# Up product of the channel sub-layer: a third pair's first two products ahead, six raw weight slots, another bank order, and other order of sums

**Trace summary.** The page is one execution under the profiler, slowest core; times in us unless marked ns, Lnnn a source line. Parts: engine busy times, 40 slices in busy tenths (PEclk is TensorE's granted clock), DMA queues, the critical chain, the costliest instruction groups (busy, mean ns, idle before and its releaser), DMA issues. The chain is left out here.

```text
span 2659.6 us, 35247 instructions
## 1 busy us (share of the span) xinstructions
PE 2581.3 (97%) x12624; PEld 2160.0 (81%) x12624; DVE 1874.8 (70%) x2063; ACT 1189.5 (45%) x2096; POOL 1311.8 (49%) x811
## 2 busy tenths in 40 slices
PE   8999999999999999899999999999998999999997
PEld 7888888888888888788888777878886888888886
DVE  7666477778777777787877666654358788677567
ACT  5533144444444444666676454442244222244443
POOL 4232255554555555488878723454501766534224
PEclk9999999999999999999999999999999999999999
DMA  4635443434334342466766744433341444376674
GB/s 177 200 143 187 149 140 95 135 95 132 106 102 129 95 135 90 139 192 204 212 194 191 246 149 151 154 134 123 127 143 48 157 164 159 140 244 210 213 243 143
DMA packets 208107, 411.52 MB, mean 155 GB/s; under 512 B 19648, under 2 KB 100160, under 8 KB 207936
## 3 DMA queue, kind: packets, MB, share of 16 engines
q1 hardware_dynamic: 207936, 409.27, 46.6%
HBM read 289.01 MB, written 120.19 MB: 154 GB/s over the span
## 5 line engine op out<-in xcount | busy, mean ns | idle before, releaser
L1517 POOL TENSOR_TENSOR sb_beta<-sb_beta,sb_rest 128x128 f32<-128x128 f32 (+7 forms) x128 | 164.2, 1283 | 355.2 <-DVE sb_rest L1577 355.2
L1341 PE MATMUL sb_psg<-uh,sb_wl 128*128 128x512 f32 x768 | 309.3, 403 | 0.0
L1341 PE MATMUL sb_psg<-ul,sb_wh 128*128 128x512 f32 x768 | 303.7, 396 | 0.0
L1341 PE MATMUL sb_psg<-uh,sb_wh 128*128 128x512 f32 x768 | 303.1, 395 | 0.0
L3385 PE MATMUL ff_ps<-ff_mh,ff_total 128*128 128x512 f32 x896 | 277.9, 391 | 6.6 <-DVE ff_total L3888 6.6
L1577 DVE TENSOR_TENSOR_SCAN sb_rest<-sb_rest,sb_begins 128x128 f32<-128x128 f32 (+7 forms) x128 | 196.8, 1537 | 102.5 <-ACT sb_rest L1456 101.7
L3385 PEld LDWEIGHTS ff_ps<-ff_mh,ff_total 128*128 128x128 f32 x896 | 169.0, 189 | 43.1 <-issue 7.8
L2530 PE MATMUL first_ps<-uh,mg_wh 128*128 128x512 f32 x480 | 192.6, 401 | 5.6 <-DVE ul L2735 4.9
L2530 PE MATMUL first_ps<-uh,mg_wl 128*128 128x512 f32 x480 | 187.9, 391 | 0.0
L2530 PE MATMUL first_ps<-ul,mg_wh 128*128 128x512 f32 x480 | 187.7, 391 | 0.0
L3385 PE MATMUL ff_ps<-ff_ml,ff_total 128*128 128x512 f32 x448 | 175.0, 391 | 0.0
(11 more groups left out here) (449 smaller groups left out, 7237.4 us busy)
## 6 DMA issues: line engine op xcount, KB each, us to landing
sb_w<-in_w_in SPq DMA_DIRECT2D x48, 512.0 KB, 4.8
scratch_proj<-sb_out SPq DMA_DIRECT2D x48, 512.0 KB, 2.9
ff_w<-in_w_down SPq DMA_DIRECT2D x96, 256.0 KB, 3.5
sb_k<-scratch_qk SPq DMA_DIRECT2D x64, 256.0 KB, 6.1
ssd_arow<-scratch_decay SPq DMA_DIRECT2D x32, 512.0 KB, 5.6
mg_gate<-scratch_proj SPq DMA_DIRECT2D x32, 512.0 KB, 3.5
ff_w<-in_w_up SPq DMA_DIRECT2D x32, 512.0 KB, 3.8
mg_w<-in_w_branch SPq DMA_DIRECT2D x30, 512.0 KB, 4.4
```

Source lines behind the costliest of these rows:

```text
L1341: last = nc.tensor.matmul(ps_g[:, h], l[:, s, k], r[:, k, h * HALF:(h + 1) * HALF], start=(k == 0 and j == 0), stop=(k == KB - 1 and j == 2))
L1517: nc.gpsimd.tensor_tensor(beta[:, i % 3, 0:cols], beta[:, i % 3, 0:cols], rest[:, i % 3, 0:cols], ALU.mult).then_inc(weighted, 1)
```

**Old kernel.**

| what | value |
|---|---|
| time, median of 3 runs | 2658.1 us (2653.93 to 2658.68) |
| the profiled execution's own time | 2661.36 us |
| its span | 2659.6 us |
| TensorE matmul (PE) busy | 2581.3 us, 97% |
| VectorE (DVE) busy | 1874.8 us, 70% |
| ScalarE (ACT) busy | 1189.5 us, 45% |
| GpSimd (POOL) busy | 1311.8 us, 49% |
| PE busy from 2031 to 2057 us | 16.57 of 26 us |
| DVE busy from 2031 to 2057 us | 24.60 of 26 us |
| PE busy from 2057 to 2340 us | 283 of 283 us |

**Task.**

```python
h = h + rms_norm(mix, norm_mix_post[layer])          # h: 1024 tokens x 1024
u = rms_norm(h, norm_mlp_pre[layer])
ff = jnp.square(jax.nn.relu(u @ w_up[layer])) @ w_down[layer]   # w_up: 1024 x 4096, w_down: 4096 x 1024
h = h + rms_norm(ff, norm_mlp_post[layer])
```

**Change tried.** Products 1 and 2 of pair 2 run right behind those of pairs 0 and 1, ahead of product 5 of pair 0; for that, pair 2's front is rounded and split earlier on ScalarE and VectorE, and its product 1 is copied within pair 0's round. Raw weights get three more slots in a new tile, so that six items are loaded ahead. Banks are dealt out in another order, with other waits of TensorE. On GpSimd the sums of f of pair 0 come before the weight sums of pair 2 instead of behind them. The number of operations of each kind is the same. Cut to its core (waits of products 1, 4, 6 changed likewise):

```diff
-    EARLY = [(p, c) for p in (1, 2) for c in range(2)] + [(p, c) for c in range(2) for p in (5, 6, 7, 4, 3)]
-    SEQUENCE = EARLY + [(p, c) for c in range(2, PAIRS) for p in PRODUCTS]
-    BANKS = (0, 1, 4, 5, 6, 7, 2, 3)
-    BANK_OF = {at: BANKS[n % len(BANKS)] for n, at in enumerate(SEQUENCE)}
+    AHEAD = 3
+    EARLY = [(1, 0), (1, 1), (2, 0), (2, 1), (1, 2), (2, 2)] + [(p, c) for c in range(AHEAD) for p in (5, 6, 7, 4, 3)]
+    SEQUENCE = EARLY + [(p, c) for c in range(AHEAD, PAIRS) for p in PRODUCTS]
+    FIRST_BANKS, BANKS = (0, 1, 4, 5, 6, 7, 2, 3, 0, 1, 4, 5, 6), (2, 3, 0, 1, 4, 7, 5, 6)
...
-        return (KB + n) % RAW
+        return (2, 0, 1, 3, 4, 5)[n % (2 * RAW)]
...
-            if 1 <= t <= RAW:
+            if 1 <= t <= 2 * RAW:
                 load_item(t - 1)
-        load_item(3)
         for c in range(PAIRS):
-            for n in (2 * c + 4, 2 * c + 5):
+            for n in (2 * c + 2 * RAW, 2 * c + 2 * RAW + 1):
...
             if c == 1:
+                pool.wait_ge(summed_up, 4)
                 pool.wait_ge(t4_split, TB // 2)
...
         for c in range(1, PAIRS):
             first_weight_sums(c)
             last_weight_sums(c)
-            if c >= 2:
+            if c == 1:
+                f_sums(0)
+            if c >= 3:
                 f_sums(c - 2)
...
         def p5(c):
             pe.wait_ge(back_split[S1], c + 1)
-            if c:
+            if c == 1:
+                pe.wait_ge(c11_made, 2)
+            if c in (2, 3):
+                pe.wait_ge(c21_made, c - 1)
+            if c > 3:
                 pe.wait_ge(p1_copied, c)
...
         def p7(c):
             pe.wait_ge(back_split[S3], c + 1)
+            if c == 0:
+                pe.wait_ge(p1_copied, 1)
             if c == 1:
-                pe.wait_ge(c11_made, 2)
-            if c:
+                pe.wait_ge(c22_made, 1)
+                pe.wait_ge(u4_made, 1)
+            if c == 2:
+                pe.wait_ge(c11_made, 3)
+            if c > 2:
                 pe.wait_ge(u2_made, c)
...
         p2(1)
-        pe.wait_ge(m_scaled, TB)
+        p1(2)
+        p2(2)
         pe.wait_ge(gained, TB)
         for c in range(PAIRS):
-            if c >= 2:
+            if c >= AHEAD:
                 p1(c)
...
         root_of_h(TB - 1)
+        round_front(2)
         copy_p1(0)
...
             for which in (S1, S2, S3, A22, S4):
+                if c == 0 and which == S3:
+                    copy_p1(2)
                 if more:
                     round_back(which, c + 1)
...
         first_pair_sum(S1)
+        rest_of_front(2)
         scale_turned(7)
...
         for c in range(PAIRS):
             more = c + 1 < PAIRS
-            if c + 2 < PAIRS:
+            if AHEAD <= c + 2 < PAIRS:
                 rest_of_front(c + 2)
```

More of the change, by code:

```diff
@@ L2861, in layout @@
         by_name |= {"gains": sb("gains", [P, KB], F32), "mstats": sb("mstats", [P, 6, TB], F32),
-                    "stats": sb("stats", [P, 5, TB], F32)}
+                    "stats": sb("stats", [P, 5, TB], F32), "more": sb("more", [P, RAW, D], F32)}
         return by_name
@@ L2869, in mix_and_mlp @@
     kept = layout(ctx, "", F32R)
-    vh, vl, mh, ml, raw, square = (kept[n] for n in ("vh", "vl", "mh", "ml", "w", "sq"))
+    vh, vl, mh, ml, raw, more_raw, square = (kept[n] for n in ("vh", "vl", "mh", "ml", "w", "more", "sq"))
     gains, m_stats, stats = (kept[n] for n in ("gains", "mstats", "stats"))
@@ L2898, in mix_and_mlp @@
     PRODUCTS = (1, 5, 2, 6, 7, 4, 3)
-    EARLY = [(p, c) for p in (1, 2) for c in range(2)] + [(p, c) for c in range(2) for p in (5, 6, 7, 4, 3)]
-    SEQUENCE = EARLY + [(p, c) for c in range(2, PAIRS) for p in PRODUCTS]
-    BANKS = (0, 1, 4, 5, 6, 7, 2, 3)
-    BANK_OF = {at: BANKS[n % len(BANKS)] for n, at in enumerate(SEQUENCE)}
-    DOWN_PS = ((0, 1, 5, 6), (4, 7, 2, 3))
+    AHEAD = 3
+    EARLY = [(1, 0), (1, 1), (2, 0), (2, 1), (1, 2), (2, 2)] + [(p, c) for c in range(AHEAD) for p in (5, 6, 7, 4, 3)]
+    SEQUENCE = EARLY + [(p, c) for c in range(AHEAD, PAIRS) for p in PRODUCTS]
+    FIRST_BANKS, BANKS = (0, 1, 4, 5, 6, 7, 2, 3, 0, 1, 4, 5, 6), (2, 3, 0, 1, 4, 7, 5, 6)
+    BANK_OF = {at: FIRST_BANKS[n] if n < len(FIRST_BANKS) else BANKS[(n - len(FIRST_BANKS)) % len(BANKS)]
+               for n, at in enumerate(SEQUENCE)}
+    DOWN_PS = ((1, 4, 5, 6), (7, 2, 3, 0))
     GROUP_OF = {1: 0, 6: 0, 7: 0, 4: 0, 5: 1, 3: 1, 2: 1}
@@ L2934, in mix_and_mlp @@
     gains_loaded = sem("gains")
-    w_loaded, tile_loaded = [sem(f"wld{s}") for s in range(RAW)], [sem(f"tld{s}") for s in range(T_SLOTS)]
+    w_loaded, tile_loaded = [sem(f"wld{s}") for s in range(2 * RAW)], [sem(f"tld{s}") for s in range(T_SLOTS)]
     o_hi, o_split, m_hi, m_split = (sem(n) for n in ("ohi", "osplit", "mhi", "msplit"))
@@ L2974, in raw_slot, with raw_item @@
     def raw_slot(n):
-        return (KB + n) % RAW
+        return (2, 0, 1, 3, 4, 5)[n % (2 * RAW)]
     def raw_loads(n):
-        return (KB + n) // RAW + 1
+        return (2, 3, 3, 0, 0, 0)[n % (2 * RAW)] + n // (2 * RAW) + 1
+    def raw_item(n):
+        s = raw_slot(n)
+        return raw[:, s] if s < RAW else more_raw[:, s - RAW]
     def quarter_of(n, k_half):
-        return raw[:, raw_slot(n), k_half * HALF:(k_half + 1) * HALF]
+        return raw_item(n)[:, k_half * HALF:(k_half + 1) * HALF]
     def by_token(flat):
@@ L3055, in raw_free @@
         def raw_free(n):
+            before = n - 2 * RAW
             if n < RAW:
                 sp.wait_ge(o_split, KB - RAW + n + 1)
[L3058 to L3065, removed]
+            elif before >= 0:
+                sp.wait_ge(summed_up, 4 * (before // 2 + 1))
+                if before % 2:
+                    sp.wait_ge(back_split[A22], before // 2 + 1)
+                else:
+                    sp.wait_ge(front_split, before // 2 + 1)
         def load_item(n):
             raw_free(n)
-            sp.dma_start(raw[:, raw_slot(n)], w_up[n]).then_inc(w_loaded[raw_slot(n)], 16)
+            sp.dma_start(raw_item(n), w_up[n]).then_inc(w_loaded[raw_slot(n)], 16)
         def store_lower(c):
@@ L3298, in p1 @@
             pe.wait_ge(front_split, c + 1)
-            if c >= 2:
+            if c == 2:
+                pe.wait_ge(m_scaled, TB)
+            if c == 3:
+                pe.wait_ge(u3_made, 2)
+            if c > 3:
                 pe.wait_ge(c12_made, c - 1)
@@ L3309, in p2 @@
         def p2(c):
-            if c >= 2:
+            if c == 3:
+                pe.wait_ge(c12_made, 2)
+            if c > 3:
                 pe.wait_ge(c22_made, c)
@@ L3316, in p6 @@
             pe.wait_ge(back_split[S2], c + 1)
-            if c:
+            if c == 1:
+                pe.wait_ge(p1_copied, 3)
+            if c == 2:
+                pe.wait_ge(c12_made, 1)
+            if c == 3:
+                pe.wait_ge(c22_made, 3)
+                pe.wait_ge(u4_made, 3)
+            if c > 3:
                 pe.wait_ge(c11_made, c)
@@ L3330, in p4 @@
             pe.wait_ge(back_split[A22], c + 1)
+            if c == 0:
+                pe.wait_ge(p1_copied, 2)
             if c == 1:
-                pe.wait_ge(c22_made, 1)
-                pe.wait_ge(u4_made, 1)
-            if c:
+                pe.wait_ge(u2_made, 1)
+            if c == 2:
+                pe.wait_ge(c22_made, 2)
+                pe.wait_ge(u4_made, 2)
+            if c > 2:
                 pe.wait_ge(u3_made, c)
@@ L3340, in p3 @@
             if c == 0:
-                pe.wait_ge(p1_copied, 1)
-            if c:
+                pe.wait_ge(c11_made, 1)
+            if c == 1:
+                pe.wait_ge(u3_made, 1)
+            if c == 2:
+                pe.wait_ge(u2_made, 2)
+            if c > 2:
                 pe.wait_ge(c21_made, c)
@@ L3508, in round_front @@
                 act.wait_ge(p_done[2], c - T_SLOTS + 1)
-            nc.scalar.activation(mh[:, up_slot(c)].rearrange("p k n -> p (k n)"), raw[:, raw_slot(2 * c)],
+            nc.scalar.activation(mh[:, up_slot(c)].rearrange("p k n -> p (k n)"), raw_item(2 * c),
                                  ACT.Copy).then_inc(front_hi, 1)
@@ L3811, in rest_of_front @@
             hi, lo = (x[:, up_slot(c)].rearrange("p k n -> p (k n)") for x in (mh, ml))
-            nc.vector.tensor_tensor(lo, raw[:, raw_slot(2 * c)], hi.bitcast(F32), ALU.subtract).then_inc(front_split, 1)
+            nc.vector.tensor_tensor(lo, raw_item(2 * c), hi.bitcast(F32), ALU.subtract).then_inc(front_split, 1)
         def rest_of_back(which, c):
```

**Forecast.** TensorE waits for VectorE where the change acts; later pairs run at TensorE's pace. A lead of about 7 us is taken back by GpSimd's new order, pair 2 ending 3.5 us later: 2661.5 us, range 2656.0 to 2667.0.

**Outcome.** The edit hardly moved the run time (+0.23%).

The changed kernel takes 2665.09 us, the median of 10 runs (2663.36 to 2669.09), against 2658.7 us of 10 runs of the kernel before. The ratio is 1.0023, 95% interval 1.0015 to 1.0032: slower by about 6 us.

The account below looks back on a forecast made before the run.

Parts of the forecast that it names:

- The gap before pair 0's product 5 is filled, a lead of about 7 us: On TensorE, pair 2's products 1 and 2, 5.4 us, fill it; about 7 us lead at pair 1's product 5.
- The time near 2661.5 us, no change within 0.2%: Whole kernel: 2661.5 us, range 2656.0 to 2667.0; chances faster 0.12, same 0.58, slower 0.30.
- Pair 2 ends 3.5 us later than before: On TensorE: product 7 starts near 2085 against 2082.8, low clock behind; pair 2 ends near 2094.5 against 2091.0.
- The strongest way to a slower time: In pair 2's chain, GpSimd and VectorE slow each other throughout: product 7 at 2089, time 2666 us.
- I expect the new order on GpSimd to take it back: On GpSimd, pair 2's weight sums follow pair 0's sums of f, ending about 2073.5; this takes back the lead.
- Were the chain not to bind, the lead would stay, at 2650 us: In pair 2, if the chain through GpSimd and VectorE to product 7 did not bind: lead kept, 2650 us.

**Why the prediction was right in the range and wrong in the main cause.**

The main cause of the 6 us is TensorE's wait for a PSUM bank. Product 7 of pair 2 was given the bank that product 2 of pair 2 holds since it runs ahead, and that bank comes free only with `c11` of pair 2, the VectorE operation that adds product 2 out of it, late in VectorE's program. TensorE stands 8.01 us for it and then runs product 7 at the low clock, 5.26 us in place of 2.72. With `c11` of pair 2 moved ahead on VectorE, and nothing else, the kernel took 2655.45 us in place of 2665.09. The second cause is the new order on GpSimd. Putting the old order back alone gave 2662.46 us, not clearly less, since the wait for the bank stayed; with `c11` ahead as well (at a somewhat later place) the kernel took 2648.93 us in place of 2655.45, so there the order is worth 6.5 us, and the kernel is below the one before (2658.7). In the traced stretch from the first up product to product 1 of pair 3, `c11` ahead saved 9.93 us with the new order and 8.33 with the old one, and the old order saved 5.25 us with `c11` late and 3.65 with it ahead. No run gave the banks out in another order with `c11` left where it was.

- *The gap before pair 0's product 5 is filled, a lead of about 7 us.* Right in the mechanism, about 1 us short in size. Pair 1's product 5 started 0.71 us earlier than before with two products more done, 5.44 us (two at 2.72): 6.2 us. At the end of pair 1, where the slow clock had cost the kernel before more, it was 7.7 us. The forecast was 7 us, and 8 to 9 with the better clock.
- *The time near 2661.5 us, no change within 0.2%.* 2665.09 us lay in the range of 2656 to 2667, and the direction was right, but the ratio, 1.0023, is a little beyond 0.2%. That the range held does not speak for the cause that was forecast: with the old order of sums the time lay in it too, at 2662.46 us.
- *Pair 2 ends 3.5 us later than before.* The mechanism was there, link by link, and the size was too small: 8.2 us. Product 7 of pair 2 was put 2.2 us behind the kernel before and came 5.6 us behind (69.31 us behind the first up product against 63.75, the latter reckoned as six products behind pair 1's product 4). Of these 3.4 us the squared `c12` of pair 0 was 0.9 us later than reckoned, GpSimd's eight operations took 11.8 us with their gaps where 11 were reckoned, and VectorE's leg to `c11` 12.64 us where the sum had about 11.5; the rest are handovers between engines, 0.1 to 0.3 us each. From product 7 to the end of pair 2 it was 10.77 us, where three products at 2.72 take 8.16: the low clock cost 2.6 us, where about 1.3 were reckoned.
- *The strongest way to a slower time: GpSimd and VectorE slow each other throughout the chain, product 7 at 2089 and 2666 us.* Both numbers came near: 69.31 us behind the first up product is 2088.4 on the forecast's clock, and the time was 2665.09 us. The slowing was there in part only. Of VectorE's operations up to `c11` three took 1.26 to 1.75 us in place of 0.68, about 2.7 us in all, and of GpSimd's eight five took 1.25 to 1.28 us. So the numbers came near partly by other terms, and by luck as far as this mechanism goes.
- *"I expect the new order on GpSimd to take it back."* This step failed. I held the late sums for the cause and the bank for a link behind them. With the old order alone product 7 of pair 2 came 64.68 us behind the first up product, 4.63 us sooner than in the changed kernel, but the bank's wait stayed, 8.57 us: TensorE was ready for product 7 earlier as well, and VectorE, beside a GpSimd that was busy for 13.56 of 15.01 us, took 14.86 us for the operations that had taken 12.64. `c11` of pair 2 was never reached in time, in either order.
- *"Were the chain not to bind, the lead would stay, at 2650 us."* That holds: with the old order and `c11` ahead the kernel took 2648.93 us.

The slowing of VectorE agrees with what the Trainium skill says on the page "SBUF — State Buffer", section "SBUF: two separate sides": VectorE operations with two SBUF inputs and GpSimd operations that read SBUF exclude each other by a lock on a shared port pair. In the traces of this case, VectorE operations with two SBUF inputs (the rest of a sum, the squaring) took 0.68 or 0.69 us while GpSimd stood and mostly 1.04 to 1.83 us beside it, whereas additions with one input from PSUM stayed at 0.67 to 0.69 us throughout.

**What to carry to other kernels.**

Work taken ahead holds its output buffers longer: before giving such a buffer to a later product, look for the operation that frees it and for its place in its engine's program, not only for whether it could run by then. When products move ahead, the operations that empty their banks have to move with them. And when a chain of several waits is found, test each link by itself, since undoing the first may only uncover the next.

**What the runs showed of the hardware that was not expected.**

Whether the clock fell behind a short wait differed between executions of the same instructions. The changed kernel and the three made from it have the same program up to product 7 of pair 0, and each was traced once. Behind 1.89 to 1.91 us of idle that product's row is 4.27 and 4.48 us long in two of them, at granted clocks of 0.67 and 0.64, and 3.00 and 2.98 us in the other two, at 1.00. Behind the 8.01 us wait the granted clock was 0.50 throughout the product.
